# Column halves in two PSUM banks ahead of three layer norms, and an earlier gates tile, in an eight-core encoder layer

## Chip, cores and metric

One Trainium2 chip, all eight cores running the same program, each on its own 64 of the 512 tokens at the end. The metric is device time in microseconds (us) of the slowest core, lower is better. Engines are named as in the profile: PE is TensorE, DVE VectorE, ACT ScalarE, POOL GpSimd, SP the queue that issues the weight loads.

## The reference, cut to what matters

One encoder layer with four post-norms; x is 512 x 1024, all in float32.

```python
for l in range(DEPTH):      # DEPTH = 1, ALPHA = 2 ** 0.25
    x = layer_norm(ALPHA * x + 0.5 * swiglu(x, ffn1_w_gate[l], ffn1_w_up[l], ffn1_w_down[l]), ln1_g[l], ln1_b[l])
    x = layer_norm(ALPHA * x + hybrid_mixer(x, mix_w_in[l], ...), ln2_g[l], ln2_b[l])
    x = layer_norm(ALPHA * x + memory_cross_attention(x, mem, ...), ln3_g[l], ln3_b[l])
    x = layer_norm(ALPHA * x + 0.5 * swiglu(x, ffn2_w_gate[l], ffn2_w_up[l], ffn2_w_down[l]), ln4_g[l], ln4_b[l])
# hybrid_mixer: z = x @ w_in, split into the windowed attention (SWA, with sinks), the forgetting attention (FoX)
#   and sigmoid gates; merged = g0 * (o_swa @ w_branch_swa) + g1 * (o_fox @ w_branch_fox); returns merged @ w_out
# memory_cross_attention: 4 heads of softmax(q k^T) v over 256 memory tokens, then @ w_o
# swiglu: (silu(x @ w_gate) * (x @ w_up)) @ w_down, inner width 2816
```

## The kernel before, in words

The first stage (up to about 375 us) does the first feed-forward for all 512 tokens on every core. The change doesn't touch it. Behind it a core computes keys and values for all tokens, but queries, gates, both branches, the memory attention and the second feed-forward only for its own 64 rows.

**Split products.** Weights and activations are float32, kept as a high and a low part. A unit is 128 x 2048 weights (1 MB). SP loads the 70 units of `STREAM` in order into raw slots; a slot is loaded again when its last user is done (`W_SLOT`, `W_BEFORE`). ScalarE makes the high part of each half unit (`prep_to`), VectorE the low part (`split_to`). `x_pair`, `so_pair`, `fo_pair`, `y_pair` and `h_pair` hold the high part of 64 rows in columns 0 to 63 and the low part in 64 to 127, so one product with the weights' high part and one with their low part give everything; the bank's lower 64 rows are added to the upper 64. Units in `UNSPLIT` are multiplied as they are, in fp32, and need no split.

**Own tiles.** `own_tile` makes one 512-column tile in bank `tile % 3` and first waits until the tile three before it has been read (`tile_out`). ScalarE copies the lower rows (`low_rows`, or `both_rows` for tiles that are turned), VectorE adds them (`add_rows`, or `add_to_residual` ahead of a norm). Tile numbers: gates 2 to 5, `T_SWA_OUT` 6 and 7, `T_FOX_OUT` 8 and 9, `T_MIX` 10 and 11, `T_MEM_Q` 12 and 13, `T_MEM_OUT` 14 and 15, `T_FFN` 16 to 27, `T_DOWN` 28 and 29.

**Order.** It is written out by hand, one queue for each engine, with semaphores between them. PE's queue in the FoX stretch: `fox_token_values(1)`, FoX scores, `gate_tile(3)`, then turned probabilities, `own_tile(T_SWA_OUT)` and `fox_values` in turns, `memory_values(0)`, the two fox_out tiles, `memory_values(1)`, the turns of `merged`, the mixer's output tiles 10 and 11. `memory_values(i)` are products that depend on nothing near them. In this stretch ACT and DVE make the softmax of FoX, the gates, and prepare and split the units that come next, all in the order of their own queues.

**Norms.** `own_layer_norm(n)` (n = 0, 1, 2 for LN2, LN3, LN4) follows two residual tiles on DVE: statistics, then for each half of 512 columns `centred_half` and `normal_half`; POOL computes the reciprocal deviation. For n < 2 PE turns each half (`turn_x`), ACT copies its high part and DVE subtracts (`x_low_half`), and only then the next tile's products start. PE meanwhile runs `memory_values(2)` (LN2) or `keep_warm`, small products that nobody reads (LN3).

**Second feed-forward.** Six pairs of gate and up tiles (`ffn_wide` 20 units, `ffn_last` 2); each is evicted by ACT, turned by PE, and the product with silu becomes `h_pair`. `ffn_down` (11 units) adds up tiles 28 and 29 together, row by row, except that the last two units are done for tile 28 first. The turn of the last up tile (`turn_up(5)`) stands ahead of the fourth down unit.

## Time and profile before

| | |
|---|---|
| time, three runs | 641.17, 643.64, 656.53 us (median 643.64) |
| the profiled execution's own time | 641.07 us |
| its span on the slowest core (3) | 639.3 us; the eight cores lie between 633.9 and 639.3 |
| busy in the span | PE 97%, DVE 79%, ACT 58%, POOL 17% |
| weights streamed | 70 loads of 1 MB, 12.5 us to landing (median) |

The span runs from the first to the last instruction of the slowest core; the execution's time is 1.8 us more. All rows below are of that core. Times in them are us from the span's start. In a timeline row stand start, length, engine, line of the kernel, operation, out<-in, shape and how many instructions are merged in it, and in brackets the engine's idle time just before and what ended it. PEclk is the granted share of TensorE's clock: 1.00 is 2.4 GHz, 0.50 is 1.2 GHz. A pipelined product's length holds its run-out, so what a product costs is the distance to the next start.

### The profile page before, as it was taken

What the parts mean: (1) busy time and instruction counts of PE and PEld (TensorE: products, weight loads), DVE (VectorE), ACT (ScalarE), POOL (GpSimd) and SP (SyncE); (2) the same over time, 40 slices, a digit from 0 to 9 for tenths busy, and PEclk for the clock granted to TensorE, in tenths of its full rate; (3) what the DMA queues carried; (4) which work ended last, traced back from release to release, by engine and by line L of the source; (5) the groups of instructions that cost most, each with busy time, mean ns of one, the idle gap of its engine ahead of it and who ended that gap; (6) DMA issues with size and microseconds to landing.
All of it is one profiled execution on the core that took longest, in us unless ns stands there. A gap on an engine that the chain in (4) does not pass through costs nothing.

```text
span 639.3 us, 9464 instructions; the slowest of 8 cores (633.9 to 639.3 us)
## 1 busy us (share of the span) xinstructions
PE 618.3 (97%) x3690; PEld 532.3 (83%) x3690; DVE 503.5 (79%) x610; ACT 369.6 (58%) x505; POOL 107.2 (17%) x94
## 2 busy tenths in 40 slices
PE   7999999999999999999999999999999999999994
PEld 6888989999999999999988997787687578677963
DVE  3775988699699869977887973658689776888887
ACT  3564565365356545554553764668597465678881
POOL 1040340532243053305102200000000100100000
PEclk9999999999999999999999999999999999899998
DMA  8959956894997599469975985469899999999960
GB/s 263 276 153 275 204 130 168 260 246 101 269 200 191 140 280 208 116 186 265 212 209 173 302 268 179 132 194 297 264 343 339 343 339 305 267 346 344 344 250 16
DMA packets 34299, 150.23 MB, mean 235 GB/s; under 512 B 3888, under 2 KB 3888, under 8 KB 24784
## 3 DMA queue, kind: packets, MB, share of 16 engines
q1 hardware_dynamic: 24688, 119.95, 58.4%
q0 software_dynamic: 9568, 29.69, 22.6%
q8 instruction: 29, 0.48, 0.3%
q14 instruction: 14, 0.11, 0.1%
HBM read 127.34 MB, written 2.36 MB: 203 GB/s over the span
## 4 chain that ended last, share of the span: by engine, by line
PE 80%; issue 14%; DVE 2%; ACT 1%; DMA 1%; POOL 0%; POOLq 0%; SPq 0%; DVEq 0%; ACTq 0%
PE bank L920 28%; PE bank L839 10%; PE bank L846 9%; PE bank L840 9%; PE bank L841 9%; PE bank L1068 3%; PE bank L1069 3%; PE bank L1064 1%; DMA raw<-in_ffn_plain 1%; PE bank L865 1%; DVE w_low L1824 1%; PE bank L1106 1%; PE bank L1308 1%; PE bank L1159 1%; PE bank L1327 1%
## 5 line engine op out<-in xcount | busy, mean ns | idle before, releaser
L1824 DVE TENSOR_TENSOR w_low<-w_raw,w_high 128x1024 fp32r<-128x1024 f32 x126 | 145.8, 1218 | 24.7 <-ACT w_high L1575 24.6
L1575 ACT ACTIVATE w_high<-w_raw 128x1024 fp32r<-128x1024 f32 x126 | 123.3, 1049 | 1.1 <-DMA w_raw<-in_stream 1.0
L1824 DVE TENSOR_TENSOR ring_lo<-raw,ring_hi 128x1024 fp32r<-128x1024 f32 x60 | 75.9, 1267 | 35.3 <-ACT ring_hi L1413 34.7
L1413 ACT ACTIVATE ring_hi<-raw 128x1024 fp32r<-128x1024 f32 x60 | 63.2, 1058 | 55.9 <-DMA raw<-in_ffn_groups 25.7
L920 PE MATMUL bank<-xT_hi,ring_hi 128*128 128x256 f32 x288 | 81.5, 283 | 0.0
L920 PE MATMUL bank<-xT_lo,ring_hi 128*128 128x256 f32 x288 | 81.5, 283 | 0.0
L920 PE MATMUL bank<-xT_hi,ring_lo 128*128 128x256 f32 x288 | 81.5, 283 | 0.0
L920 PE MATMUL bank<-x_s,ring_hi 128*128 128x256 f32 x432 | 78.5, 283 | 0.6 <-issue 0.6
L920 PEld LDWEIGHTS bank<-x_s,ring_hi 128*128 128x128 f32 x432 | 68.2, 192 | 2.0 <-issue 1.0
L920 PE MATMUL bank<-x_s,ring_lo 128*128 128x256 f32 x216 | 61.1, 283 | 0.0
L1068 PE MATMUL bank<-w_high,x_pair 128*128 128x512 f32 (+1 forms) x144 | 55.9, 392 | 0.0
L920 PEld LDWEIGHTS bank<-xT_hi,ring_hi 128*128 128x128 f32 x288 | 55.2, 192 | 0.4
L920 PEld LDWEIGHTS bank<-xT_lo,ring_hi 128*128 128x128 f32 x288 | 55.2, 192 | 0.4
L920 PEld LDWEIGHTS bank<-xT_hi,ring_lo 128*128 128x128 f32 x288 | 55.2, 192 | 0.0
L1069 PE MATMUL bank<-w_low,x_pair 128*128 128x512 f32 (+1 forms) x144 | 53.9, 379 | 0.0
L1975 DVE TENSOR_TENSOR xa<-xa,bank 128x512 f32<-128x512 f32 x66 | 42.2, 680 | 0.0
L1413 ACT ACTIVATE ring_hi<-wd 128x1024 fp32r<-128x1024 f32 x28 | 29.5, 1054 | 20.6 <-PE bank L846 8.2
L920 PEld LDWEIGHTS bank<-x_s,ring_lo 128*128 128x128 f32 x216 | 41.4, 192 | 0.0
L1455 ACT ACTIVATE corner<-bank 128x512 f32<-128x512 f32 x27 | 16.1, 595 | 36.7 <-PE bank L920 34.6
L1824 DVE TENSOR_TENSOR ring_lo<-wd,ring_hi 128x1024 fp32r<-128x1024 f32 x28 | 34.2, 1220 | 1.8 <-ACT ring_hi L1413 1.7
L707 POOL TENSOR_TENSOR gate_t<-raw 128x1024 f32<-128x1024 f32 x9 | 25.6, 2840 | 39.0 <-issue 23.8
L1068 PEld LDWEIGHTS bank<-w_high,x_pair 128*128 128x128 f32 x144 | 27.1, 188 | 5.6 <-issue 0.7
(317 smaller groups left out, 1435.0 us busy)
## 6 DMA issues: line engine op xcount, KB each, us to landing
w_raw<-in_stream SPq DMA_DIRECT2D x70, 1024.0 KB, 12.5
raw<-in_ffn_groups SPq DMA_DIRECT2D x36, 512.0 KB, 7.6
wd<-in_ffn_w_down SPq DMA_DIRECT2D x10, 1024.0 KB, 9.9
t<-in_ffn_w_down SPq DMA_DIRECT2D x10, 512.0 KB, 10.6
raw<-raw POOLq DMA_DIRECT2D x9, 512.0 KB, 5.0
raw<-gate_t POOLq DMA_DIRECT2D x9, 512.0 KB, 6.9
raw<-in_ffn_plain SPq DMA_DIRECT2D x8, 512.0 KB, 8.2
t<-wd POOLq DMA_DIRECT2D x5, 512.0 KB, 10.9
```

The source lines that it names most:

```text
L707: nc.gpsimd.tensor_tensor(gate_t1[:, :], b11, b12, ALU.add).then_inc(gate_sum[0], 1)
L839: pe.matmul(dst, hi, mhi, start=start, stop=False)
L840: pe.matmul(dst, hi, mlo, start=False, stop=False)
L841: return pe.matmul(dst, lo, mhi, start=False, stop=stop)
L846: mm = pe.matmul(dst, a, b, start=False, stop=True, skip_group_check=True)
L920: mm = pe.matmul(dst, a[:, k, cols], b[:, k, :], start=fresh, stop=True, skip_group_check=True)
L1068: pe.matmul(dst, act_pair, hi[:, j, cols], start=start, stop=False)
L1069: return pe.matmul(dst, act_pair, lo[:, j, cols], start=False, stop=stop)
L1413: nc.scalar.activation(dst, src, copy).then_inc(unit_hi, 1)
L1575: nc.scalar.activation(w_highs[HIGH_SLOT[u]][:, cols], w_raw[W_SLOT[u]][:, cols], copy).then_inc(w_hi, 1)
L1824: nc.vector.tensor_tensor(dst, src, hi.bitcast(F32), ALU.subtract).then_inc(done, 1)
L1975: nc.vector.tensor_tensor(dst, dst, product_bank(q, bb), ALU.subtract if q in (4, 5) else ALU.add)\
```

## The change

Five things, all behind the first feed-forward:

1. The second tile ahead of each own norm (11, 15, 29) is made as two halves of 256 columns, in banks `tile % 3` and `(tile + 1) % 3`. ACT copies and DVE adds each half by itself (`low_rows_by_parts`, `add_parts_to_residual`); the statistics are taken over four stretches of 256 columns. In the down product tile 29's halves are added up in their two banks from the first row on, so its start waits for all tiles up to 27; the last two units are done for tile 28, then for one half, then for the other.
2. In `own_layer_norm` both halves are centred and normalised ahead of both low halves, where the first low half stood between them.
3. `gate_tile(3)` goes ahead of the FoX scores. `memory_values(0)` takes its place behind them, and swa_out's second tile goes behind the last `fox_values`. The stream, ACT's and DVE's queues follow; on DVE fox_out's first unit and the low part of `fo_pair` now come ahead of the second swa_out tile's addition. The turned probabilities alternate between banks 3 and 7.
4. ffn_wide's first unit is split; it, and the last two units of mem_out, are prepared and split earlier. The filler in LN3 has 36 instead of 48 products and uses another bank.
5. LN4's gains are loaded by SP behind the stream instead of by POOL; two semaphores become one.

```diff
 STREAM = (("fox_k0", 1), ("swa_kv", 1), ("swa_q", 2), ("fox_k1", 1), ("fox_q", 2), ("fox_v0", 1), ("gates0", 2), ("gates1", 2),
-          ("gates2", 2), ("fox_v1", 1), ("gates3", 2), ("swa_out", 2), ("mem_v0", 1), ("fox_out", 2), ("mem_v1", 1),
+          ("gates2", 2), ("fox_v1", 1), ("gates3", 2), ("mem_v0", 1), ("swa_out", 2), ("fox_out", 2), ("mem_v1", 1),
...
-UNSPLIT = frozenset((U["mix_out"] + 3, U["mem_q"], U["ffn_wide"], U["ffn_wide"] + 7, U["ffn_wide"] + 15, U["ffn_down"] + 1,
+UNSPLIT = frozenset((U["mix_out"] + 3, U["mem_q"], U["ffn_wide"] + 7, U["ffn_wide"] + 15, U["ffn_down"] + 1,
...
+PARTED = (T_MIX + 1, T_MEM_OUT + 1, T_DOWN + 1)
+def low_count(tile, part=1):
+    return sum((n not in FOLDED) + (n in PARTED) for n in range(tile)) + (1 + part if tile in PARTED else 1)
+def part_columns(part):
+    return slice(HALF // 2 * part, HALF // 2 * (part + 1))
+TURN_FOX_P, TURN_MERGED, TURN_X, TURN_MEM_Q, TURN_MEM_P, MEM_OUT = (3, 7), (3, 7), (3, 5), (0, 3), (3, 5), (4, 6)
+LAYER_NORM_WAIT = 36
...
+        def part_bank(tile, part):
+            return ps[(tile + part) % TILE_BANKS][:, 0:HALF // 2]
...
-                elif W_SLOT[u] == 7:
+                elif W_SLOT[u] in (7, 9):
...
+            sp.wait_ge(own_norm, 4)
+            sp.dma_start(gain[:, :], t["ln4_g"].to_broadcast([CHUNK, D])).then_inc(last_gains, 16)
+            sp.dma_start(bias[:, :], t["ln4_b"].to_broadcast([CHUNK, D])).then_inc(last_gains, 16)
...
+            def parted_tile(tile, u, acts):
+                for part in range(2):
+                    pe.wait_ge(tile_out, tile + part - TILE_BANKS + 1)
+                    for k in range(KC):
+                        mm = multiply(part_bank(tile, part), acts[:, k, :], u + k // 4, k % 4, HALF, part_columns(part), k == 0,
+                                      k == KC - 1)
+                        if part == 1 and k % 2 == 1:
+                            mm.then_inc(w_used, 1)
+                    if part == 0:
+                        mm.then_inc(part_made, 1)
...
+            gate_tile(PAIRS - 1)
...
-                elif m >= 2:
+                elif m == 1:
+                    pe.wait_ge(f_exps, PAIRS)
+                else:
                     pe.wait_ge(f_probT_out, m - 1)
                 for b in range(TB):
-                    mm = pe.transpose(bank(3 + m % 2)[:, P * b:P * (b + 1)], prob_f[:, m, P * b:P * (b + 1)], ident[:, :])
+                    mm = pe.transpose(bank(TURN_FOX_P[m % 2])[:, P * b:P * (b + 1)], prob_f[:, m, P * b:P * (b + 1)], ident[:, :])
...
-            gate_tile(PAIRS - 1)
+            pe.wait_ge(f_exps, 2)
+            memory_values(0)
             fox_turned_probs(0)
             own_tile(T_SWA_OUT, U["swa_out"], so_pair, 1)
-            fox_turned_probs(1)
-            fox_values(0)
-            own_tile(T_SWA_OUT + 1, U["swa_out"] + 1, so_pair, 1)
-            for m in range(2, PAIRS):
+            for m in range(1, PAIRS):
                 fox_turned_probs(m)
                 fox_values(m - 1)
             fox_values(PAIRS - 1)
-            memory_values(0)
+            own_tile(T_SWA_OUT + 1, U["swa_out"] + 1, so_pair, 1)
...
-            own_tile(T_MIX + 1, U["mix_out"] + 2, y_pair)
+            parted_tile(T_MIX + 1, U["mix_out"] + 2, y_pair)
...
-            own_tile(T_MEM_OUT + 1, U["mem_out"] + 2, y_pair)
-            keep_warm(T_FFN, LAYER_NORM_WAIT)
+            parted_tile(T_MEM_OUT + 1, U["mem_out"] + 2, y_pair)
+            keep_warm(T_FFN + 1, LAYER_NORM_WAIT)
...
-            for e in range(2):
-                pe.wait_ge(tile_out, T_DOWN + e - TILE_BANKS + 1)
+            pe.wait_ge(tile_out, T_DOWN)
...
+                    for cols, dst in ((slice(0, HALF), tile_bank(T_DOWN)[:, :]),
+                                      (slice(HALF, HALF + HALF // 2), part_bank(T_DOWN + 1, 0)),
+                                      (slice(HALF + HALF // 2, D), part_bank(T_DOWN + 1, 1))):
...
+            last_rows = [(u, j) for u in range(W_UNITS - LAST_UNITS, W_UNITS) for j in range(2)]
+            for u, j in last_rows:
+                k = 2 * (u - U["ffn_down"]) + j
+                pe.wait_ge(h_lo, k // 4 + 1)
+                mm = multiply(tile_bank(T_DOWN)[:, :], h_pair[:, k, :], u, j, D, slice(0, HALF), False, k == D_FF // P - 1)
+            mm.then_inc(w_used, LAST_UNITS)
+            for part in range(2):
+                for u, j in last_rows:
+                    k = 2 * (u - U["ffn_down"]) + j
+                    mm = multiply(part_bank(T_DOWN + 1, part), h_pair[:, k, :], u, j, D,
+                                  slice(HALF + HALF // 2 * part, HALF + HALF // 2 * (part + 1)), False, k == D_FF // P - 1)
+                if part == 0:
+                    mm.then_inc(part_made, 1)
+                else:
+                    mm.then_inc(w_used, LAST_UNITS)
...
+            def low_rows_by_parts(tile, last_unit):
+                act.wait_ge(tile_out, tile)
+                for part in range(2):
+                    cols = part_columns(part)
+                    if part == 0:
+                        act.wait_ge(part_made, PARTED.index(tile) + 1)
+                    else:
+                        act.wait_ge(w_used, used_count(last_unit))
+                    nc.scalar.activation(rows_lo[:, cols], part_bank(tile, part)[CHUNK:P, :], copy).then_inc(rows_lo_out, 1)
...
-            for half in range(2):
-                prep_to(U["swa_out"] + half + 1)
-                low_rows(T_SWA_OUT + half, U["swa_out"] + half)
-                fox_probs_out(half + 1)
-                gates_tanh(half + 1)
-            fox_probs_out(PAIRS - 1)
-            gates_tanh(PAIRS - 1)
+            prep_to(U["swa_out"] + 1)
+            low_rows(T_SWA_OUT, U["swa_out"])
+            for m in range(1, PAIRS):
+                fox_probs_out(m)
+                gates_tanh(m)
             prep_to(U["fox_out"])
             outputs_high(6, f_values, PAIRS, fo_pair, fo_hi)
+            low_rows(T_SWA_OUT + 1, U["swa_out"] + 1)
...
+            prep_to(U["ffn_wide"])
             for half in range(2):
-                prep_to(U["mem_out"] + 3)
-                low_rows(T_MEM_OUT + half, U["mem_out"] + 2 * half + 1)
+                (low_rows, low_rows_by_parts)[half](T_MEM_OUT + half, U["mem_out"] + 2 * half + 1)
...
-                split_to(U["swa_out"] + half + 1)
+                if half == 0:
+                    split_to(U["swa_out"] + 1)
+                else:
+                    split_to(U["fox_out"])
+                    outputs_low(6, fo_hi, fo_pair, fo_lo)
...
-            split_to(U["fox_out"])
-            outputs_low(6, fo_hi, fo_pair, fo_lo)
...
+            def add_parts_to_residual(tile, last_unit):
+                for part in range(2):
+                    cols = part_columns(part)
+                    dst = x_own[:, HALF:D][:, cols]
+                    if part == 0:
+                        dve.wait_ge(part_made, PARTED.index(tile) + 1)
+                    else:
+                        dve.wait_ge(w_used, used_count(last_unit))
+                    step(nc.vector.scalar_tensor_tensor(out=dst, in0=dst, scalar=ALPHA, in1=part_bank(tile, part)[0:CHUNK, :],
+                                                        op0=ALU.mult, op1=ALU.add))
+                    dve.wait_ge(rows_lo_out, low_count(tile, part))
+                    ins = nc.vector.tensor_tensor(dst, dst, rows_lo[:, cols], ALU.add)
+                    if part == 0:
+                        step(ins)
+                    else:
+                        ins.then_inc(tile_out, 1)
+                        dve.wait_ge(tile_out, tile + 1)
+                    ins = nc.vector.bn_stats(stats[:, 2 + part, :], dst)
+                step(ins)
...
-                centred_half(n, 0)
-                normal_half(n, 0)
-                centred_half(n, 1)
+                dve.wait_ge(own_mean, 2 * n + 1)
+                nc.vector.tensor_scalar(veps[:, :], mv[:, 1:2], LN_EPS, None, ALU.add).then_inc(own_mean, 1)
                 if n < 2:
-                    x_low_half(n, 0)
-                normal_half(n, 1)
+                    dve.wait_ge(own_gains, 32 * (n + 1))
+                else:
+                    dve.wait_ge(last_gains, 32)
+                for half in range(2):
+                    centred_half(n, half)
+                    normal_half(n, half)
                 if n < 2:
-                    x_low_half(n, 1)
+                    for half in range(2):
+                        x_low_half(n, half)
...
+            split_to(U["mem_out"] + 2)
             for e in range(2):
+                if e == 1:
+                    split_to(U["mem_out"] + 3, 0)
                 dve.wait_ge(mo_hi, e + 1)
                 low(half_blocks(low_columns(y_pair), e), turned_half(MEM_OUT[e]), half_blocks(high_columns(y_pair), e), mo_lo)
+            split_to(U["ffn_wide"])
```

## Rows read from the trace of the kernel before

**Rows 1.** Windows: length, busy (x) of PE (then PEld, DVE, ACT, POOL), PEclk, DMA, GB/s.
```profile
479.92:483.72 3.80, 3.79 (x16) 1.00 1.01 354
...
600.63:602.79 2.16, 2.16 (x16) 1.00 1.01 326
...
607.83:611.20 3.37, 3.37 (x8) 1.00 0.97 333
...
508.00:510.00 2.00, 2.00 (x4) 0.72 (x4) 1.70 (x3) 2.00 (x3) 0.71 (x2) 0.59 1.08 373
510.00:512.00 2.00, 2.00 (x4) 0.88 (x3) 2.00 (x2) 2.00 (x4) 0.00 (x0) 0.56 1.00 332
...
550.00:552.00 2.00, 2.00 (x3) 0.67 (x2) 2.00 (x3) 2.00 (x3) 0.33 (x1) 0.50 1.07 303
...
560.00:600.00 40.00, 40.00 (x197) 31.42 (x195) 34.86 (x37) 32.56 (x43) 0.00 (x0) 1.00 1.01 347
```

**Rows 2.** Timeline of PE, FoX stretch to the mixer's output.
```profile
455.02 0.47 PE L1222 MATMUL bank<-bias_rows,selects 128*128 128x512 f32 x1 [0.78 <-ACT vf L1416]
...
464.19 0.60 PE L1236 MATMUL bank<-ident,prob_f 128*128 128x128 f32 x4
...
490.52 0.47 PE L1068 MATMUL bank<-w_high,y_pair 128*128 128x512 f32 x1 [0.73 <-issue]
```

**Rows 3.** Timeline of PE in the two inner norms.
```profile
507.39 0.46 PE L1092 MATMUL bank<-ident,xa 64*128 64x64 f32 x4 [1.58 <-DVE xa L2315]
...
541.63 5.42 PE L1106 MATMUL bank<-ident_b 128*128 128x256 bf16 x48
...
549.02 0.48 PE L1092 MATMUL bank<-ident,xa 64*128 64x64 f32 x4 [1.58 <-DVE xa L2315]
```

**Rows 4.** Timeline of DVE, FoX stretch to the mixer's output.
```profile
474.95 2.36 DVE L1824 TENSOR_TENSOR w_low<-w_raw,w_high 128x1024 fp32r<-128x1024 f32 x2 [0.97 <-ACT w_high L1575]
...
478.13 4.63 DVE L1824 TENSOR_TENSOR w_low<-w_raw,w_high 128x1024 fp32r<-128x1024 f32 x4
...
486.99 2.34 DVE L1824 TENSOR_TENSOR w_low<-w_raw,w_high 128x1024 fp32r<-128x1024 f32 x2
489.99 0.76 DVE L2274 SCALAR_TENSOR_TENSOR y_pair<-bank,y_pair 128x256 fp32r<-128x256 f32 x2 [0.65 <-ACT y_pair L1743]
```

**Rows 5.** Timeline of PE, ACT, DVE around the start of the down product.
```profile
605.01 3.88 ACT L1575 ACTIVATE w_high<-w_raw 128x1024 fp32r<-128x1024 f32 x4
...
605.90 0.47 PE L1068 MATMUL bank<-w_high,h_pair 128*128 128x512 f32 x1
...
608.80 0.36 ACT L1617 ACTIVATE ffn_up_rows<-bank 128x256 f32<-128x256 f32 x1
...
613.69 0.29 DVE L2354 SCALAR_TENSOR_TENSOR hidden<-silu,bank 128x128 f32<-128x128 f32 x1 [2.98 <-PE bank L1098]
...
616.37 11.44 DVE L1824 TENSOR_TENSOR w_low<-w_raw,w_high 128x1024 fp32r<-128x1024 f32 x10
```

**Rows 6.** Timeline of DVE: half-width operations, then the last residual to its aggregate.
```profile
461.32 0.88 DVE L1824 TENSOR_TENSOR so_pair<-bank,so_pair 64x256 fp32r<-64x256 f32 x2 [0.20 <-ACT so_pair L1416]
...
628.69 0.68 DVE L2282 SCALAR_TENSOR_TENSOR xa<-xa,bank 64x512 f32<-64x512 f32 x1 [0.88 <-PE bank L1069]
...
632.87 0.20 DVE L2293 BATCH_NORM_AGGREGATE mv<-stats 64x2 f32<-64x12 f32 x1
```

**Rows 7.** Timeline of ACT, FoX stretch: start, length, line, tiles, idle before.
```profile
454.28 2.07 ACT L1416 ACTIVATE vf<-bank 128x512 f32<-128x512 f32 x4 [5.13 <-PE bank L841]
...
473.80 2.00 ACT L1575 ACTIVATE w_high<-w_raw 128x1024 fp32r<-128x1024 f32 x2
```

**Rows 8.** Timeline of DVE ahead of the second inner norm.
```profile
535.61 4.62 DVE L1824 TENSOR_TENSOR w_low<-w_raw,w_high 128x1024 fp32r<-128x1024 f32 x4
540.15 0.67 DVE L2282 SCALAR_TENSOR_TENSOR xa<-xa,bank 64x512 f32<-64x512 f32 x1
```

**Rows 9.** DMA issues from 400 on: count, KB each, median us to landing.
```profile
gain<-in_ln_g POOLq DMA_DIRECT2D x3, 256.0 KB, 8.6
```

More of the change, by code:

```diff
@@ L171 @@
 FOLDED = (T_FOX_Q, T_MEM_Q, T_MEM_Q + 1, *range(T_FFN, T_DOWN))
-def low_count(tile):
-    return sum(n not in FOLDED for n in range(tile + 1))
-TURN_MERGED, TURN_X, TURN_MEM_Q, TURN_MEM_P, MEM_OUT = (3, 7), (3, 5), (0, 3), (3, 5), (4, 6)
-LAYER_NORM_WAIT = 48
+PARTED = (T_MIX + 1, T_MEM_OUT + 1, T_DOWN + 1)
[5 more added lines that the diff above has]
+LAYER_NORM_WAIT = 36
 LAST_UNITS = 2
@@ L1715, in fox_probs_out @@
                     act.wait_ge(f_values, m - 1)
-                high(prob_fT[:, m % 2, :, :].rearrange("p b q -> p (b q)"), bank(3 + m % 2), f_probT_out)
+                high(prob_fT[:, m % 2, :, :].rearrange("p b q -> p (b q)"), bank(TURN_FOX_P[m % 2]), f_probT_out)
             gates_tanh(0)
@@ L1747, in _ @@
                 prep_to((U["mem_v2"], U["mem_q"] + 1)[half])
-                low_rows(T_MIX + half, U["mix_out"] + 2 * half + 1)
+                (low_rows, low_rows_by_parts)[half](T_MIX + half, U["mix_out"] + 2 * half + 1)
             def x_high_part(n):
@@ L2135, in _, with split_to @@
             ffn(0, U_FFN1, xa)
-            ready_units, steps_done = [0], [0]
-            def split_to(last):
-                for u in range(ready_units[0], last + 1):
-                    for half in range(2 if u not in UNSPLIT else 0):
+            ready_halves, steps_done = [0], [0]
+            def split_to(last, last_half=1):
+                end = used_count(last, last_half)
+                for n in range(ready_halves[0], end):
+                    u, half = n // 2, n % 2
+                    if u not in UNSPLIT:
                         cols = slice(UNIT // 2 * half, UNIT // 2 * (half + 1))
@@ L2145, in split_to @@
                         low(w_lows[W_SLOT[u]][:, cols], w_raw[W_SLOT[u]][:, cols], w_highs[HIGH_SLOT[u]][:, cols], w_lo)
-                ready_units[0] = max(ready_units[0], last + 1)
+                ready_halves[0] = max(ready_halves[0], end)
             def step(ins):
@@ L2276, in _, with add_to_residual @@
                                                op1=ALU.subtract).then_inc(m_lo, 1)
-            def add_to_residual(tile, last_unit, half):
-                dst = columns_half(x_own, half)
+            def add_to_residual(tile, last_unit):
+                dst = x_own[:, 0:HALF]
                 dve.wait_ge(w_used, used_count(last_unit))
@@ L2286, in add_to_residual @@
                 dve.wait_ge(tile_out, tile + 1)
-                ins = nc.vector.bn_stats(stats[:, half, :], dst)
-                if half == 1:
-                    step(ins)
+                for part in range(2):
+                    nc.vector.bn_stats(stats[:, part, :], dst[:, part_columns(part)])
+            def add_parts_to_residual(tile, last_unit):
+                for part in range(2):
+                    cols = part_columns(part)
[15 more added lines that the diff above has]
+                step(ins)
@@ L2291, in own_layer_norm @@
             def own_layer_norm(n):
                 nc.vector.bn_aggr(mv[:, :], stats[:, :, :]).then_inc(own_mean, 1)
-                dve.wait_ge(own_mean, n + 1)
-                nc.vector.tensor_scalar(veps[:, :], mv[:, 1:2], LN_EPS, None, ALU.add).then_inc(own_veps, 1)
-                dve.wait_ge(own_gains, 32 * (n + 1))
-                centred_half(n, 0)
-                normal_half(n, 0)
-                centred_half(n, 1)
-                if n < 2:
-                    x_low_half(n, 0)
@@ L2323, in _ @@
                 split_to((U["mix_out"] + 2, U["mem_v2"])[half])
-                add_to_residual(T_MIX + half, U["mix_out"] + 2 * half + 1, half)
+                (add_to_residual, add_parts_to_residual)[half](T_MIX + half, U["mix_out"] + 2 * half + 1)
             own_layer_norm(0)
@@ L2419, in memory_values @@
         unit(w["mem_w_v"], 4 * (i % 2), 4, HALF * (i // 2), HALF)
+    memory_values(0)
     tiles(w_swa)
-    memory_values(0)
     tiles(w["mix_w_branch_fox"])
```

41 lines of the change are left out of this document (15 added, 26 removed).

## Prediction

> **What bounds the kernel now.** I read the windows first. From 560 to 600 TensorE is busy in all 40.0 us, VectorE in 34.9 and ScalarE in 32.6, so there TensorE's own instructions set the pace [rows 1]. The exceptions are what the change aims at, and they stand in the timelines: TensorE idles 0.78 us ahead of the FoX scores and 0.73 ahead of the mixer's output tile [rows 2], and 1.58 us in each of the two inner norms, between the turns of the two halves [rows 3]. After the first of these pauses the granted clock reads 0.59 and 0.56 for 4 us [rows 1]: that is 1.2 instead of 2.4 GHz for most of it, and (0.41 + 0.44) x 2 = 1.7 us lost. Behind the second norm it reads 0.50 again [rows 1]. The second thing to see is how close behind TensorE the other two run. VectorE works without a stop from 474.95 to the merged output's weights, which begin at 486.99, and has only 0.65 us to spare when it gets to y_pair [rows 4]. Its last run of ten splits, 616.37 + 11.44 = 627.81 [rows 5], ends where TensorE needs the last weights, and after 628.69 VectorE alone carries the end [rows 6].
>
> I sum against the profiled execution, 641.07 us, of which the span is 639.3 and 1.8 lies around it. The three timed runs scatter from 641.17 up (median 643.64), so the profile is at their lower edge. Estimates below are mine, worked out from the rows.
>
> **1. Halves as such.** Sixteen products of 512 columns are busy 3.79 us, sixteen of 256 columns 2.16 [rows 1]; each run's end holds some 0.16 of run-out, so 0.227 and 0.125 apiece, and two halves cost at most 0.02 more than a whole. With 16 such pairs in the memory output tile, 8 in the mixer's (its other unit is fp32, priced by columns) and 36 in the down product, that is 0.3, 0.2 and 0.3 to 0.7 us of TensorE time. I take 0.3 in each norm tile; for the down product 0.1, because VectorE's splits run beside it and end last there.
>
> VectorE's part: three operations of 64x512 on each of two halves take 632.87 - 628.69 = 4.18 us [rows 6], 0.70 each. A 64x256 operation takes 0.44 [rows 6]. New count: two of 512, two statistics of 256, then six of 256: 1.4 + 8 x 0.40 (0.35 to 0.44) = 4.6. So **+0.4 to +0.5** wherever VectorE is the last to finish, and that is so in all three norms. The Trainium skill (Perfetto Trace Analysis, Optimizing Scalar/DVE Operations) says that breaking up instructions can let work end sooner if these engines aren't saturated, and that grouping is better if they are. By its estimate of 0.06 to 0.125 us per extra instruction the four added ones would cost 0.25 to 0.5. The trace agrees, with 0.44 for a half against 0.70 for a whole [rows 6], and VectorE is the saturated one here: the rule speaks against the change.
>
> **2. The FoX stretch.** Now gates tile 3 stands after the scores, and it and the two swa_out tiles keep TensorE busy while ScalarE and VectorE do the softmax. Moved ahead (17 products x 0.227 = 3.9 us) it covers the eviction of vf, which starts at 454.28 [rows 7]; the 0.9 us at 455.02 goes. ScalarE's eviction starts 1.0 later, as the first swa_out unit is now prepared behind fox_v1, still inside the 3.9. Scores and swa values take 464.19 - 455.02 - 3.9 = 5.3 [rows 2]; then memory_values(0) comes, 24 x 0.227 = 5.5. The first turned probabilities are therefore made at 455.02 - 0.9 + 3.9 + 5.3 + 5.5 = 468.8, not 464.19: **4.6 us later**. What hung on them before is queued in order on ScalarE: prob_fT, the next swa_out unit, and at 473.80 fox_out's first unit, 9.6 us after the turn [rows 7]. In the new order one unit less (2.0 us, mem_v0, done early) and one tile's rows less (0.7) lie between, so 6.9: ScalarE gets to it at 475.7, 1.9 late. VectorE follows it (474.95 before [rows 4]), and then has two operations more to do ahead of the four splits, the second swa_out tile's addition and its gate product, 1.4 us, which before lay ahead of fox_out's unit. So its four splits start at 478.13 + 3.3, and the run behind them has no gap: the output's split at 486.99 + 3.3, its end, and y_pair. The 0.65 of slack is the only cushion: y_pair's low half, and with it TensorE's 490.52 [rows 2, 4], come **2.6 us later**. The bounds: if VectorE could use the wait before 470 for splits, nothing is lost and the 0.9 is won (-0.9); if each ScalarE step also slips behind TensorE's turns, +3.5. I take +2.6, as the queue order is written out.
>
> The loads on the stream queue move too: mem_v1 waits for the fourth score 3 us longer, three units behind it go with it; their weights are wanted 20 us later, so nothing.
>
> **3. First inner norm.** The first part of the mixer's tile wants the second half of its split unit after four products of 256 columns instead of 512, 4 x 0.1 = 0.4 us sooner, and VectorE, 2.6 late, doesn't have it sooner; with 0.3 for the halves the tile ends 0.7 later relative to its start. VectorE reaches the first part late, because a split like that of 486.99 (mem_v2's, 2.34 [rows 4]) precedes it, so the parts buy nothing. What is won is the order of the norm's halves: the second normalised half no longer waits for ScalarE's copy and x_low of the first. Before, two turns of some 0.4 with 1.58 of idle between them [rows 3] make 2.4 us up to the first product; now a turn, ScalarE's copy (0.4) and the low half (0.44, as in [rows 6]) make some 1.3: -1.1. Net for this norm: 0.7 - 1.1 and rounding, **-0.5**. With 1.4 us of light work instead of 2.4 I expect no fall of the clock behind it: **-1.7** on the slowest core (0 to -1.7; the cores that keep 1.0 through this stretch win nothing).
>
> **4. Second inner norm.** VectorE has three splits instead of four between the low half and the residual (535.61, 4 x 1.16, then 540.15 [rows 8]): -1.1; parts +0.5. Norm halves reordered: -1.1, of which 0.3 is not reached, as the low half queues behind the second normalised one. The filler falls from 48 to 36 products (541.63, 5.42 [rows 3]), 4.0 us, and ends before VectorE, so it is no bound. Together **-1.4**. The low-activity time stays near 2.3 us, so I leave the clock as it is. ffn_wide's first unit is split now: eight products of 0.227 = 1.8 instead of 3.37 [rows 1]: **-1.6**. Its splitting, 2.0 on ScalarE and 2.3 on VectorE, stands where four splits became three, and is counted there. Up to here: 2.6 - 0.5 - 1.7 - 1.4 - 1.6 = -2.6.
>
> **5. Down product.** The second bank of tile 29 is that of tile 27, the last up tile. TensorE therefore waits for tile 27's eviction before the first down product, where it waited for tile 26. It begins that product at 605.90, behind the turn that follows tile 27; but ScalarE, in order, first prepares two units (605.01, 3.88) and evicts tile 27 at 608.80, 0.36 long [rows 5]. Those stand behind hidden_high(4), which comes from TensorE's own turns, so the wait moves along with TensorE and isn't absorbed: 609.2 - 605.9 = **+3.3** (2.7 to 3.5). Queued behind it are turn_up(5), which VectorE already awaits for 2.98 us at 613.69, and then its split, low half and ten splits [rows 5], that is, the end. A stop of 3.3 us is twice the one after which the clock fell; I add **+1.5** (0 to 1.7).
>
> **6. Tail, and what costs nothing.** Residual in parts: +0.5, with 0.1 from the down product. The last gains go from the POOL queue to the end of the stream queue, two loads of 256 KB (8.6 us to land [rows 9]). They are issued about 600 and wanted past 628; without that cover the norm would wait for them, up to 8.6. Their absence at 549 frees the stream a little, and it binds nothing there.
>
> Sum: -2.6 + 3.3 + 1.5 + 0.6 = **+2.8**, so 641.07 + 2.8 = 643.9.
>
> **The rivals.** (a) *The FoX order is free*: VectorE's chain isn't last, step 2 gives -0.9 to 0 and the rest stays: 640.4 to 641.3. For it: TensorE's work really does fill its own hole. Against it: VectorE's unbroken row from 478.13 on. 0.20. (b) *The down wait is short*, since ScalarE is ahead by then; then 3.3 and 1.5 go: 639.1, or 636 along with (a). Against it: 608.80 lies right behind four preparations that start with a product of the same stage. 0.12. (c) **Slower**: clock. The new stops of about 2 us at fox_out and of 2.6 ahead of y_pair, and that in the down product, all bring 1.2 GHz, and the first norm keeps its own: 1.7 + 1.7 more, 647.3. It decides if these stops do what the 1.58 us with its turns did in both norms [rows 1, 3]. For it: three stops of that size or more where there were two. Against it: two of them are broken by turns and products. 0.18. (d) The forecast: 0.50.
>
> **The numbers.** Forecast 643.9; its own range is 642 to 645.7. To hold 8 in 10 I reach down to (a) and part of (b), 639.5, and up to (c), 648. Over 2% means 12.8 us on this kernel, about what its measurement can tell from no change; all gains together, -0.9 - 2.2 - 3.0 = -6.1, are half of that, and the losses no more. So faster 0.01, same 0.95, slower 0.04, the last for a stop whose length I misjudge.
>
> **What would show it.** Step 2: the first transposes of prob_f near 468.8 instead of 464.2, TensorE idle about 2 us ahead of fox_out and again ahead of the first y_pair product near 493. Step 3: no idle between the two turns, clock 1.00 behind them. Step 4: eight split products in 1.8 us at the start of ffn_wide. Step 5: 3 us of idle ahead of the first h_pair product, ended by ScalarE's ffn_up_rows, and a clock near 0.5 behind it. I am wrong if that wait is under 1 us, or if y_pair comes before 491.

## The result

Ratio of the changed kernel to the kernel before: **1.0065**, 95% interval 1.004 to 1.0091, some 4.2 us slower and within the 2% that the prediction counts as the same; 643.9 was forecast, 2.8 above the profiled 641.07. In some executions of either kernel some cores run at a lower granted clock for a long stretch; such executions are left out of the ratios (the others of after took 644.42, 646.9 and 646.98 us), and such cores, 4 and 5 in the profile of after, granted 0.81 from 496 on, out of the stages below.

The stages can be compared almost exactly: from the last product of fox_v1 on, each one's length, taken from the starts of TensorE's products, agrees within 0.2 us among cores of one of these two kernels that kept their clock, mostly within 0.05. Rows below are of core 3, as before the change, unless another is named.

| from the first product of ... to that of ... (us) | before | after | forecast for the profiled core |
|---|---|---|---|
| fox_v1's last to y_pair | 36.65 | 39.13 | +2.6 |
| y_pair to mem_q | 17.27 | 16.82; 17.71 on 1 of 6 cores (clock) | -0.5 |
| mem_q to mem_out | 24.8; 26.4 on 4 of 8 cores (clock) | 24.77 | -1.7 |
| mem_out to ffn_wide | 15.16 | 13.68 | -1.4 |
| ffn_wide to the down product | 54.83; 56.47 on core 3 (clock) | 58.00 | -1.6 + 3.3 |
| down product to its last product | 24.20 | 24.47; 25.9 to 27.1 on 4 of 6 (clock) | +1.5 + 0.1 |
| last product to the end | 9.19 | 9.54 | +0.5 |

Summed on one core, the longest of before is core 3 with 185.43 us and the longest of after core 2 with 189.08: +3.65, near the 4.2 of the ratio. On core 3 alone, which kept its clock in after, the sum is 186.46, +1.03.

**The profile after.** TensorE first; the number in brackets is the idle time ahead and what ended it. It answers [rows 2, 3].

```profile
467.55 0.60 PE L1264 MATMUL bank<-ident,prob_f 128*128 128x128 f32 x4
...
478.97 0.50 PE L1081 MATMUL bank<-w_high,fo_pair 128*128 128x512 f32 x1 [1.71 <-DVE fo_pair L1868]
...
491.90 0.47 PE L1081 MATMUL bank<-w_high,y_pair 128*128 128x512 f32 x1 [1.58 <-DVE y_pair L2322]
...
507.28 0.71 PE L1117 MATMUL bank<-ident,xa 64*128 64x64 f32 x8
508.72 3.67 PE L1077 MATMUL bank<-w_raw,x_pair 128*128 128x512 f32 x8 [0.73 <-issue]
...
541.09 4.10 PE L1131 MATMUL bank<-ident_b 128*128 128x256 bf16 x36
...
546.79 0.46 PE L1117 MATMUL bank<-ident,xa 64*128 64x64 f32 x4 [1.05 <-DVE xa L2384]
...
605.20 0.50 PE L1081 MATMUL bank<-w_high,h_pair 128*128 128x512 f32 x1 [3.12 <-ACT ffn_up_rows L1660]
```

The hole of 0.78 us ahead of the scores is gone. In its place stand 1.71 us ahead of fox_out, 1.58 ahead of y_pair (0.73 before) and 3.12 ahead of the down product. In the first norm the turns of both halves are one group of eight without a pause.

VectorE, to be set against [rows 4, 6, 8]:

```profile
475.77 2.36 DVE L1868 TENSOR_TENSOR w_low<-w_raw,w_high 128x1024 fp32r<-128x1024 f32 x2 [2.34 <-ACT w_high L1607]
...
480.38 4.63 DVE L1868 TENSOR_TENSOR w_low<-w_raw,w_high 128x1024 fp32r<-128x1024 f32 x4
...
489.12 2.35 DVE L1868 TENSOR_TENSOR w_low<-w_raw,w_high 128x1024 fp32r<-128x1024 f32 x2
491.39 0.74 DVE L2322 SCALAR_TENSOR_TENSOR y_pair<-bank,y_pair 128x256 fp32r<-128x256 f32 x2
...
534.87 3.49 DVE L1868 TENSOR_TENSOR w_low<-w_raw,w_high 128x1024 fp32r<-128x1024 f32 x3
538.27 0.67 DVE L2330 SCALAR_TENSOR_TENSOR xa<-xa,bank 64x512 f32<-64x512 f32 x1
...
548.05 12.57 DVE L1868 TENSOR_TENSOR w_low<-w_raw,w_high 128x1024 fp32r<-128x1024 f32 x11
...
628.08 0.68 DVE L2330 SCALAR_TENSOR_TENSOR xa<-xa,bank 64x512 f32<-64x512 f32 x1 [0.88 <-PE bank L1082]
...
632.75 0.25 DVE L2361 BATCH_NORM_AGGREGATE mv<-stats 64x2 f32<-64x24 f32 x1
```

fox_v1's last product starts at 453.86 before and at 452.76 after, so the run of four splits is now 27.62 us behind it, where it was 24.27. The row of eleven splits from 548.05 on, which a twelfth follows without a pause, is the one to remember: one split takes 1.14 us (12.57 for eleven), and TensorE's groups of four products behind ffn_wide's first unit start at 549.41, 550.45, 551.68, 552.72, 553.86 and 555.00, 1.04 to 1.23 us apart.

ScalarE, to be set against [rows 5, 7]:

```profile
474.62 1.99 ACT L1607 ACTIVATE w_high<-w_raw 128x1024 fp32r<-128x1024 f32 x2
...
601.00 3.88 ACT L1607 ACTIVATE w_high<-w_raw 128x1024 fp32r<-128x1024 f32 x4
604.79 0.36 ACT L1660 ACTIVATE ffn_up_rows<-bank 128x256 f32<-128x256 f32 x1
```

Tile 27 is evicted behind four preparations, as before, and TensorE now waits for it. Windows, with [rows 1] for the columns: the fp32 products of mem_q at full clock, then the down product's start on core 3 and on core 7.

```profile
508.72:512.00 3.28, 3.28 (x9) 1.59 (x9) 3.28 (x4) 3.28 (x4) 0.00 (x0) 1.00 1.03 340
...
605.20:610.00 4.80, 4.80 (x22) 3.53 (x23) 1.50 (x2) 2.01 (x3) 0.00 (x0) 1.00 1.00 346
```
```profile
606.60:612.00 5.40, 5.40 (x15) 3.97 (x16) 1.46 (x2) 1.96 (x3) 0.00 (x0) 0.50 1.02 367
```

After the same stop of 3.12 us core 3 kept 2.4 GHz and core 7 worked on at 1.2.

### The profile page after: what moved, and what is told of

Its sections match the earlier page's. It is cut to its first block, busy times and chain, and to the rows that moved or that the text cites. A ratio compares the mean times of both kernels' runs of the same rounds, so it can differ in the third digit from the quotient of the medians.

```text
span 657.2 us, 9614 instructions; the slowest of 8 cores (638.6 to 657.2 us)
## 1 busy us (share of the span) xinstructions
PE 634.0 (96%) x3754; PEld 552.2 (84%) x3754; DVE 509.6 (78%) x624; ACT 372.1 (57%) x510; POOL 105.8 (16%) x92
## 4 chain that ended last, share of the span: by engine, by line
PE 76%; issue 16%; DVE 5%; DMA 1%; ACT 1%; POOLq 0%; POOL 0%; SPq 0%; DVEq 0%; ACTq 0%
PE bank L933 28%; PE bank L859 9%; PE bank L852 9%; PE bank L853 9%; PE bank L854 9%; DVE w_low L1868 3%; PE bank L1081 2%; PE bank L1082 2%; PE bank L1077 1%; DMA raw<-in_ffn_plain 1%; PE bank L878 1%; PE bank L1334 1%; PE bank L1353 1%; ACT w_high L1607 1%; PE bank L1184 1%
## 5 line engine op out<-in xcount | busy, mean ns | idle before, releaser
L1868 DVE TENSOR_TENSOR w_low<-w_raw,w_high 128x1024 fp32r<-128x1024 f32 x128 | 148.3, 1217 | 30.9 <-ACT w_high L1607 30.8
L1607 ACT ACTIVATE w_high<-w_raw 128x1024 fp32r<-128x1024 f32 x128 | 125.4, 1049 | 5.2 <-DMA w_raw<-in_stream 3.0
L1868 DVE TENSOR_TENSOR ring_lo<-raw,ring_hi 128x1024 fp32r<-128x1024 f32 x60 | 80.1, 1338 | 34.7 <-ACT ring_hi L1445 34.4
L1081 PE MATMUL bank<-w_high,x_pair 128*128 128x512 f32 (+1 forms) x148 | 61.3, 418 | 0.4 <-issue 0.4
L1082 PE MATMUL bank<-w_low,x_pair 128*128 128x512 f32 (+1 forms) x148 | 59.4, 405 | 0.0
L1081 PEld LDWEIGHTS bank<-w_high,x_pair 128*128 128x128 f32 x148 | 30.9, 208 | 6.4 <-issue 0.8
L1082 PEld LDWEIGHTS bank<-w_low,x_pair 128*128 128x128 f32 x148 | 30.9, 209 | 5.3 <-issue 0.3
```

The costliest lines, as they stand in the source:

```text
L1081: pe.matmul(dst, act_pair, hi[:, j, cols], start=start, stop=False)
L1082: return pe.matmul(dst, act_pair, lo[:, j, cols], start=False, stop=stop)
L1607: nc.scalar.activation(w_highs[HIGH_SLOT[u]][:, cols], w_raw[W_SLOT[u]][:, cols], copy).then_inc(w_hi, 1)
L1868: nc.vector.tensor_tensor(dst, src, hi.bitcast(F32), ALU.subtract).then_inc(done, 1)
```

## The experiments

Ratios are to the kernel before. The expectations count a stop of TensorE from the start of the last product ahead of it, so their 2.09, 1.80 and 3.39 us are the 1.71, 1.58 and 3.12 of the rows above.

**e1_other_bank.** The third bank of the down product is taken from elsewhere; all column parts stay.

```
+LAST_PART = 5
 def part_bank(tile, part):
-    return ps[(tile + part) % TILE_BANKS][:, 0:HALF // 2]
+    at = LAST_PART if part and tile == T_DOWN + 1 else (tile + part) % TILE_BANKS
+    return ps[at][:, 0:HALF // 2]
...
-pe.wait_ge(tile_out, T_DOWN)
+pe.wait_ge(tile_out, T_DOWN - 1)
```

> The changed kernel, with the second part of the last output tile in bank 5, which nothing uses by then, instead of in the bank of the last up tile; the down product then waits for tile 26 again, as before the change, and is still made in three column runs. Theory (the wait of 3.39 us ahead of the first h_pair product is there because two parts need a third bank, and the fallen clock behind it is its consequence): the idle time there falls below 0.3 us, no granted clock of 0.5 between the first and the last h_pair product on any undisturbed core, these two 24.5 us apart instead of 24.5 to 27.1, time 3.3 + 1.6 = 4.9 us under the changed kernel, ratio to the kernel before 0.997 to 1.001 instead of 1.0065. Rival 1 (ScalarE and VectorE are the late ones there, the wait only shows it): the idle time moves to a later h_pair product, the last one comes no more than 1 us earlier, ratio 1.005 to 1.007. Rival 2 (the clock falls for another reason): the ratio comes to 1.001 to 1.003 and 0.5 is still granted behind 605 on some cores.

Measured: **0.9968** (0.9941 to 0.9995). TensorE goes from the turn of the gate rows straight to the down product, at full clock:

```profile
601.94 0.56 PE L1125 MATMUL bank<-fold_rows,ffn_gate_rows 128*128 128x64 f32 x4
602.30 0.47 PE L1083 MATMUL bank<-w_high,h_pair 128*128 128x512 f32 x1
...
602.30:612.00 9.70, 9.70 (x55) 8.01 (x55) 6.47 (x7) 6.82 (x11) 0.00 (x0) 1.00 0.99 336
```

ffn_wide to the down product takes 54.68 instead of 58.00 us (-3.32), and the down product 24.44 on all eight cores. Both rivals fall: the stop moves nowhere, and without it the clock doesn't fall. This one choice of a bank costs 3.3 us and the clock; with another bank the rest is 0.3% faster than the kernel before.

**e2_fox_back.** The FoX stretch in the old order on all queues. TensorE's part:

```
-gate_tile(PAIRS - 1)
...
-memory_values(0)
+gate_tile(PAIRS - 1)
 fox_turned_probs(0)
 own_tile(T_SWA_OUT, U["swa_out"], so_pair, 1)
-for m in range(1, PAIRS):
+fox_turned_probs(1)
+fox_values(0)
+own_tile(T_SWA_OUT + 1, U["swa_out"] + 1, so_pair, 1)
+for m in range(2, PAIRS):
     fox_turned_probs(m)
     fox_values(m - 1)
 fox_values(PAIRS - 1)
-own_tile(T_SWA_OUT + 1, U["swa_out"] + 1, so_pair, 1)
+memory_values(0)
```

> The changed kernel with the old order of the FoX stretch (last gates tile behind the scores, mem_v0 behind the FoX values, both swa_out tiles among the turned probabilities) on all queues; parts, norm order and the rest stay. Theory (the new order costs 2.5 us, because VectorE is the later one from fox_out on): first y_pair product 36.7 us after the last product of fox_v1 instead of 39.1, TensorE idle ahead of fox_out and y_pair under 0.8 us instead of 2.09 and 1.80, ratio 1.0065 - 2.5/642 = 1.0025 (1.0015 to 1.0035). Rival (the order is free, the 2.5 us are noise of one execution or are absorbed at the first norm): ratio 1.0055 to 1.0075.

Measured: **1.0001** (0.9978 to 1.0023). y_pair comes 36.64 us behind fox_v1's last product, 2.48 earlier than in the changed kernel, and with it the idle time ahead of y_pair is back at 0.73. On six of eight cores the clock fell behind the down wait, which this kernel still has (25.8 to 27.4 us for the down product). The rival falls; the ratio lies a little under the range that was expected (1.0015 to 1.0035), which its interval reaches.

**e3_norm_order.** The kernel before, and only this:

```
-centred_half(n, 0)
-normal_half(n, 0)
-centred_half(n, 1)
+for half in range(2):
+    centred_half(n, half)
+    normal_half(n, half)
 if n < 2:
-    x_low_half(n, 0)
-normal_half(n, 1)
-if n < 2:
-    x_low_half(n, 1)
+    for half in range(2):
+        x_low_half(n, half)
```

> The kernel before with one thing of the change: in the two inner norms both normalised halves come ahead of both low halves of x. No parts, old FoX order. Theory (the reordering alone takes the pause of 1.58 us between the turns away, and with it the fallen clock behind the first norm): idle between the turns under 0.3 us at the first norm and 1.1 us earlier start of the next product at both, no 0.5 clock behind the first norm on undisturbed cores; 1.1 + 1.1 + 1.7 = 3.9 us on a core that fell, 2.2 on one that did not; ratio 0.9935 to 0.9965. Rival 1 (the order is worth something only with the parts, since VectorE ends last in the norm): ratio 0.998 to 1.000. Rival 2 (the reordering helps and the clock falls all the same): 0.996 to 0.998.

Measured: **0.9943** (0.9909 to 0.9976). The two turns of the first norm, then those of the second:

```profile
505.74 0.46 PE L1092 MATMUL bank<-ident,xa 64*128 64x64 f32 x4
506.36 0.46 PE L1092 MATMUL bank<-ident,xa 64*128 64x64 f32 x4 [0.17 <-DVE xa L2313]
...
544.66 0.46 PE L1092 MATMUL bank<-ident,xa 64*128 64x64 f32 x4
545.85 0.46 PE L1092 MATMUL bank<-ident,xa 64*128 64x64 f32 x4 [0.73 <-DVE xa L2313]
```

The pauses of 1.58 us [rows 3] shrink to 0.17 and 0.73. y_pair to mem_q takes 16.28 (-1.0), mem_out to ffn_wide 14.28 (-0.9), and no core shows a low clock behind either norm. The reordering needs no parts: in the first norm it gains twice as much without them (16.28 against 16.82).

**e4_wide_whole.** ffn_wide's first unit back among the unsplit ones.

```
-UNSPLIT = frozenset((..., U["mem_q"], U["ffn_wide"] + 7, ...
+UNSPLIT = frozenset((..., U["mem_q"], U["ffn_wide"], U["ffn_wide"] + 7, ...
```

> The changed kernel with ffn_wide's first unit not split, as before the change (eight fp32 products of 0.45 us). Theory (found in the trace after: VectorE's eleven splits behind x_low, 12.57 us without a gap, set TensorE's pace to 556, so the saving of 1.6 us that was forecast isn't there): from the first ffn product to the first turn of the gate rows 9.0 to 9.3 us as with the split unit, ratio as the changed kernel, 1.0055 to 1.0075. Rival (the forecast: the split unit saves 1.6): 10.5 us for that stretch, ratio 1.008 to 1.010.

Measured: **1.0075** (1.0039 to 1.0111). Core 5, which kept its clock:

```profile
545.98 3.70 PE L1077 MATMUL bank<-w_raw,x_pair 128*128 128x512 f32 x8
...
555.00 0.66 PE L1123 MATMUL bank<-fold_rows,ffn_gate_rows 128*128 128x64 f32 x5
```

With the fp32 unit 9.02 us to the first turn of the gate rows; with the split one 8.87 (547.18 to 556.05 in the changed kernel). mem_out to the down product is 71.54 to 71.60 with the fp32 unit and 71.66 to 71.70 with the split one. The ratio alone can't tell the theory from the rival (1.008 to 1.010), but these stages can: the saving of 1.6 us wasn't there to be had.

**e5_no_parts.** The changed kernel without its FoX order and without parts, in all three norms and in the down product; the norm order, the staging of splits and the short filler stay.

```
-PARTED = (T_MIX + 1, T_MEM_OUT + 1, T_DOWN + 1)
+PARTED = ()
...
-parted_tile(T_MEM_OUT + 1, U["mem_out"] + 2, y_pair)
+own_tile(T_MEM_OUT + 1, U["mem_out"] + 2, y_pair)
```

> What is left of the change when its two costly steps and all column parts are undone: old FoX order, down product and output tiles in whole halves, but the norm halves reordered, three splits instead of four ahead of the second norm, the shorter filler, ffn_wide's first unit split, last gains on the stream queue. Theory (each stage costs what its step costs, and the sums add): from fox_v1's last product to y_pair 36.65 us, y_pair to mem_q 16.28 (as with the reordering alone), mem_q to mem_out 24.78, mem_out to ffn_wide 13.2 (13.68 with parts less some 0.5 for them), ffn_wide to down 54.7, down 24.2, tail 9.2: 179.0, 1.2 under the reordering alone, ratio 0.9925 (0.991 to 0.9945). Rival (the parts gain something in front of the norms, as VectorE can start earlier on the first one): mem_out to ffn_wide 14.0 to 14.3, y_pair to mem_q 16.8, sum 180.5, ratio 0.9945 to 0.9965.

Measured: **0.993** (0.9904 to 0.9956). The sum is 179.7 to 179.9 rather than 179.0: mem_out to ffn_wide takes 13.90, between the theory and the rival, so here the parts save 0.22 us (13.68) and don't cost 0.5. VectorE (core 5), ahead of the second norm:

```profile
536.98 0.68 DVE L2301 SCALAR_TENSOR_TENSOR xa<-xa,bank 64x512 f32<-64x512 f32 x1 [0.67 <-PE bank L1084]
```

With one split less to make it stands 0.67 us waiting for TensorE's second half, and a first part can be added in that time. In the first norm parts cost 0.54 (16.82 against 16.28), and there it isn't VectorE that pays. Core 5 of this run, with the first y_pair product at 488.35, then core 0 of e2_fox_back, with it at 490.26:

```profile
497.84 0.68 DVE L2301 SCALAR_TENSOR_TENSOR xa<-xa,bank 64x512 f32<-64x512 f32 x1 [0.43 <-PE bank L1079]
...
499.99 0.20 DVE L2312 BATCH_NORM_AGGREGATE mv<-stats 64x2 f32<-64x12 f32 x1
...
503.21 1.05 PE L1107 MATMUL bank<-ident,xa 64*128 64x64 f32 x8
```
```profile
501.87 0.25 DVE L2361 BATCH_NORM_AGGREGATE mv<-stats 64x2 f32<-64x24 f32 x1
...
505.65 0.71 PE L1119 MATMUL bank<-ident,xa 64*128 64x64 f32 x8
```

Behind y_pair the aggregate comes at 11.64 without parts and at 11.61 with them, but the turns at 14.86 and 15.39. TensorE ends the mixer's tile 0.73 us later in parts, has `memory_values(2)` to do behind it and gets to the turns 0.53 later, with no idle time in front of them.

Core 0 shows another thing behind the second norm, the clock and VectorE beside it:

```profile
546.40:549.80 3.40, 3.40 (x10) 2.62 (x9) 3.40 (x4) 3.40 (x5) 0.00 (x0) 0.50 1.03 318
```
```profile
546.10 10.30 DVE L1841 TENSOR_TENSOR w_low<-w_raw,w_high 128x1024 fp32r<-128x1024 f32 x9
```

On four of eight cores TensorE ran at 1.2 GHz there, and ffn_wide to the down product was 54.83 against 54.68 on the others: 0.15 us. Before the change, with the fp32 unit first, the same fall cost 56.47 - 54.83 = 1.64. TensorE waits for VectorE's splits in that stretch anyway.

**e6_early_prep.** e1_other_bank with ScalarE's preparations earlier, and VectorE's splits of swa_out's second and fox_out's first unit together. ScalarE's part, then VectorE's:

```
+prep_to(U["swa_out"] + 1)
 fox_probs_out(0)
-prep_to(U["swa_out"] + 1)
+prep_to(U["fox_out"])
 low_rows(T_SWA_OUT, U["swa_out"])
 for m in range(1, PAIRS):
     fox_probs_out(m)
     gates_tanh(m)
-prep_to(U["fox_out"])
 outputs_high(6, f_values, PAIRS, fo_pair, fo_hi)
...
 if half == 0:
-    split_to(U["swa_out"] + 1)
+    split_to(U["fox_out"])
 else:
-    split_to(U["fox_out"])
     outputs_low(6, fo_hi, fo_pair, fo_lo)
```

> The changed kernel with the last part in bank 5 (as in e1_other_bank) and the new FoX order kept on TensorE; ScalarE prepares the second swa_out unit ahead of the first turned probabilities and fox_out's first unit right behind them, and VectorE splits both at once. Theory (the 2.5 us are lost in the written order of ScalarE's queue, which VectorE's splits follow; it idles 2.51 us ahead of 468.18, VectorE 3.17 ahead of 469.76): TensorE's idle ahead of fox_out, 2.09 us, falls to 0.2; VectorE's four splits start 1.5 us earlier, when ScalarE has prepared for them; first y_pair product 37.6 us (37.4 to 37.8) behind the last product of fox_v1 instead of 39.13; ratio 1.5/641 under e1_other_bank's 0.9968, 0.9945 (0.992 to 0.9965). Rival (TensorE's own order sets it, memory_values(0) of 5.5 us ahead of the turns): y_pair stays at 39.1, ratio 0.9968.

Measured: **0.9987** (0.9953 to 1.0022), which doesn't separate it from e1_other_bank and lies above the 0.992 to 0.9965 that was expected. y_pair comes at 38.11, 1.02 earlier instead of 1.5. TensorE, then ScalarE:

```profile
475.95 0.50 PE L1083 MATMUL bank<-w_high,fo_pair 128*128 128x512 f32 x1
...
479.42 0.47 PE L1083 MATMUL bank<-w_high,fo_pair 128*128 128x512 f32 x1 [1.35 <-DVE w_low L1870]
...
475.99 0.59 ACT L1645 ACTIVATE rows_lo<-bank 64x512 f32<-64x512 f32 x1 [1.07 <-PE bank L1084]
476.49 3.89 ACT L1609 ACTIVATE w_high<-w_raw 128x1024 fp32r<-128x1024 f32 x4
```

The idle time ahead of fox_out's first product is gone and stands between its two tiles. ScalarE waits 1.07 us for the second swa_out tile, which TensorE now makes behind the FoX values, and only then prepares what follows. So of the 2.48 us some 1.0 is the written order of ScalarE's and VectorE's queues, and the other 1.46 hangs, by this row, on where TensorE makes that tile; e2_fox_back removes both. The clock takes most of the gain back: on five of the six cores 0 to 5 it fell behind the stop ahead of y_pair, and y_pair to mem_q took 17.7 instead of 16.83.

**e7_filled_wait.** The changed kernel with work of no use in the wait.

```
+for _ in range(28):
+    pe.matmul(bank(5)[:, 0:WINDOW], ident_b[:, :], ...)
 pe.wait_ge(tile_out, T_DOWN)
```

> The changed kernel with 28 products of the filler kind into bank 5 ahead of the wait for tile 27: TensorE is busy for 3.3 of the 3.4 us and the wait itself stays. They are extra work and no part of the result. Theory (the clock falls behind the wait because TensorE stands still in it): first h_pair product as late as in the changed kernel, 58.0 to 58.2 us after ffn_wide's first; from there to the last one 24.5 us on every undisturbed core instead of up to 27.1; ratio 1.0065 - 1.6/641 = 1.004 (1.002 to 1.005). Rival (the clock falls for what follows the wait, the start of the h_pair products with VectorE and ScalarE busy): 0.5 granted behind 605 on most cores as before, ratio 1.0065.

Measured: **1.0022** (0.9999 to 1.0044).

```profile
602.70 3.22 PE L1386 MATMUL bank<-ident_b 128*128 128x256 bf16 x28
605.97 0.50 PE L1081 MATMUL bank<-w_high,h_pair 128*128 128x512 f32 x1
...
606.20:612.00 5.80, 5.80 (x28) 4.37 (x28) 1.28 (x2) 1.78 (x2) 0.00 (x0) 1.00 1.02 347
```

The wait is as long (57.98 from ffn_wide), and the down product takes 24.47 on all eight cores. So the fall of the clock was due to TensorE's standing still, and it costs 1.4 to 2.7 us by itself.

**e8_second_parts.** e5_no_parts with the second norm's tile in parts (and the filler in the changed kernel's bank, which goes with them).

```
-PARTED = ()
+PARTED = (T_MEM_OUT + 1,)
```

> As e5_no_parts, but the second norm's output tile made in two parts as in the changed kernel, the only place where the stage with parts was shorter (13.68 from mem_out to ffn_wide against 13.90). Theory (parts pay where VectorE waits for TensorE's last products, in the second norm, and cost elsewhere): y_pair to mem_q 16.28, mem_out to ffn_wide 13.65 to 13.70, the other stages as e5_no_parts, sum 179.5, ratio 0.9925 (0.990 to 0.995). Rival (the 0.22 us between the two kernels come from something else, the bank of the filler or the clock): 13.90 again, sum 179.8.

Measured: **0.9932** (0.9908 to 0.9956). The stage is 13.68 on all cores, the sum 179.4 to 179.5 on six of them: the theory holds. The time doesn't show it. On core 0 the down product took 25.90 instead of 24.20, at full clock; ScalarE waits 2.60 and 1.41 us there for the loads of the last two units, as in the next run.

**e9_gate_halves.** e8_second_parts, and half of the last gates tile ahead of the scores; on ScalarE the first tanh goes behind the first turned probabilities. TensorE's part:

```
 fox_token_values(1)
+gate_unit(0)
...
-gate_tile(PAIRS - 1)
+gate_unit(1)
 fox_turned_probs(0)
```

> As e8_second_parts, and the last gates tile's first unit (8 products, 1.8 us) ahead of the FoX scores, its second one behind them; ScalarE evicts that tile and the first turned probabilities ahead of the first tanh; mem_v0 and both swa_out tiles stay in the old order. Theory (1.8 us of products cover the eviction of vf, 0.8 us, and the other 1.8 us together with the scores still cover the softmax): no idle ahead of the scores, first turned probabilities 9.4 us after fox_v1's last product instead of 10.33, first y_pair product 36.2 us (35.8 to 36.6) instead of 36.65, as VectorE's run of splits starts with ScalarE's eviction some 0.5 us earlier; ratio 0.992 (0.9895 to 0.9945). Rival (ScalarE's softmax, shifted by the 1.0 us by which the scores come later, is the last one): turned probabilities at 9.4 but y_pair at 36.6 or later, sum as e8_second_parts.

Measured: **0.9927** (0.9899 to 0.9956). The turned probabilities come at 9.54 and y_pair at 36.61: the rival holds. ScalarE (core 1) from its eviction of the gates to the preparation of fox_out:

```profile
462.06:472.00 9.94, 8.74 (x57) 7.29 (x56) 9.04 (x14) 9.81 (x15) 0.00 (x0) 1.00 1.01 335
```

ScalarE is busy in 9.81 of 9.94 us. With the old order of the rest, taking away TensorE's hole of 0.8 us ahead of the scores moves y_pair by some 0.03 us: the hole was off the path. Core 0 shows ScalarE in the down product:

```profile
615.18 2.01 ACT L1616 ACTIVATE w_high<-w_raw 128x1024 fp32r<-128x1024 f32 x2 [1.95 <-DMA w_raw<-in_stream]
619.28 2.00 ACT L1616 ACTIVATE w_high<-w_raw 128x1024 fp32r<-128x1024 f32 x2 [2.09 <-DMA w_raw<-in_stream]
```

The last two units aren't there when ScalarE gets to them, and the down product takes 26.48. The down product now starts 2.6 us earlier (146.1 us behind fox_v1's last product instead of 148.7 on a core that kept its clock), while the last unit of weights lands 161.7 to 166.7 us behind fox_v1's last product, no sooner than before the change (160.7 to 167.2): the stream of weights is the next bound on cores where it lands late. The intervals of e3, e5, e8 and e9 overlap; none can be called the fastest.

## Why the prediction was right, and where it was not

The side was right, and the size 1.4 us short (2.8 for 4.2). ffn_wide's step failed; its miss and that of the clock behind the second norm cancel on the profiled core. VectorE's price for the halves, +0.4 to +0.5 in all three norms, shows in the last one only, and the second norm's sum is right by two errors of its own.

- **FoX order, +2.6: +2.48.** The turned probabilities come 4.46 us later (4.6 forecast), ScalarE's fox_out unit 1.92 (1.9), VectorE's four splits 3.35 (3.3). What the working left out is why: e6 splits it into the queue order of ScalarE and VectorE (1.0) and the place of the second swa_out tile (1.46, read from a row and not removed alone). Rival (a) is out by e2.
- **First norm, -0.5: -0.45.** The reordering gives -1.0 (e3; -1.1 forecast), the parts +0.54 (0.7). The tile does end 0.73 later, as forecast, and that is TensorE's; the +0.4 to +0.5 forecast for VectorE in each norm isn't there, as its aggregate comes no later with parts (e5). The clock's -1.7 is the 1.6 between 26.4 and 24.8.
- **Second norm, -1.4: -1.48, by a wrong sum.** Reordering -0.88 (-0.8). One split less, with the rest of the staging, gave -0.38 (e5 against e3), not -1.1, as VectorE then waits for TensorE; and the parts, for the same reason, -0.22 instead of +0.5. The Trainium skill (Perfetto Trace Analysis, Optimizing Scalar/DVE Operations) says both things, that grouping helps an engine that is saturated and breaking up one that isn't but holds others up. The second norm agrees with the latter: VectorE stands for 0.67 us, TensorE then waits for it, and parts give 0.22. The last norm, where VectorE alone carries the end, agrees with the former: four more operations, 0.49 us more. The first norm bears on neither, as TensorE was the late one there.
- **ffn_wide's first unit, -1.6: failed.** It is -0.15 (54.83 to 54.68, e1), and nothing by e4. The step priced TensorE's products, which did start within 1.8 us, and counted the added splitting where four splits had become three; but the row of splits behind x_low, 12.57 us for eleven before and after, set TensorE's pace there, and the fp32 unit had been hidden by them. The step left that row out.
- **The clock behind the second norm was left as it was.** On core 3 it no longer fell, which gave 1.6 us there and so made up for the failed step. That is luck. e5 shows that its price had gone too: 0.15 with a split unit first.
- **Down wait, +3.3: +3.32,** and its clock, +1.5 (0 to 1.7): 1.4 to 2.7 on four of six cores, nothing on core 3. e1 and e7 show both causes. Rival (b) is out. This term was sized too low, and most of the 1.4 us short lies here: on core 2, the longest of after, it is 2.65.
- **Tail, +0.6: +0.27 and +0.35.** VectorE's last residual and statistics take 4.67 instead of 4.18, as forecast. The last gains landed later than assumed (21.8 us instead of 8.6) and nothing waited for them.
- **Rival (c)** was right in kind, apart from the first norm, which didn't keep its fall: behind the new stop ahead of y_pair the clock fell on one of six cores of after, on three of eight in e1 and on five of six in e6, at 0.87 us each, and on none of eight in e2, which doesn't have the stop. At fox_out it did not. Two of the three times of after, 646.9 and 646.98, lie nearer to its 647.3 than to the forecast. In e4 three of six cores paid at both stops, with sums of 190.0 to 190.1 against 186.30 on core 5, which paid at neither.

Open: why the clock falls behind one and the same stop on some cores and not on others, and which stops the longest core of 646.9 and 646.98 paid for, as only one execution of each kernel has a trace.

## What to carry to other kernels

Before an accumulator is cut in two, look whose bank the second half takes and when that one is evicted: here a third bank cost 3.3 us of waiting and up to 2.7 of clock, and another free bank cost nothing. A faster instruction on one engine saves only where no other engine's unbroken row runs beside it to the same end; read that row first. Reordering two operations, so that TensorE's inputs come before the low halves that only follow, makes the kernel faster when it is done alone (0.9943), where the whole change makes it slower (1.0065).

## What was not expected of the hardware

The same stage takes the same time on all cores, mostly within 0.05 us, wherever the clock is the same and no load is late (the down product of e8 and e9 is the exception), so a change of 0.2 us can be read from a trace when the ratio can't show it. And a fall of TensorE's clock to 1.2 GHz cost between 0.15 and 2.7 us, by what bounded the stretch that it fell on.
